# Band's rotation moved into the full attention; output projection with the context segment first and its norms one segment behind

## The diff under test

The nine operations of the band's rotation (per tile: partner by sine, itself by cosine, sum) leave the band's rows phase and are issued on VectorE in the second to fourth step of the loop over query blocks of the full attention. In the band's rows phase GpSimd rounds the second pair of queries and ScalarE evicts the transposed values last. In each attention phase the masks are rounded ahead of the table load. The output projection takes the context segment first and then two segments of 512 in both layers; the norms of a segment all run one segment behind, with the second sum of squares behind the seventh tile; what used to lie two segments behind is gone. Places in memory move accordingly, and the first upward weights are loaded and rounded later.

```diff
@@ -2300,12 +2303,35 @@
     def load_values(self, eng):
         eng.dma_start(self.v, self.k.rows[self.tiles[3]]).then_inc(self.k.v_ahead.sem, 16)
 
+    def rope(self, dve, n, i):
+
+        k, j = self.k, n - 2
+        if not 0 <= j < 3:
+            return
+        cos, sin = k.table[:, 3 * P:3 * P + SEQ], k.table[:, 3 * P + SEQ:]
+        x, swapped = self.x[j][:, 0:SEQ], self.swapped[j][:, 0:SEQ]
+        if i == 3:
+            dve.wait_ge(k.table_ahead.sem, k.table_ahead.at(16))
+            dve.wait_ge(k.swapped_ahead[j].sem, k.swapped_ahead[j].at(32))
+            dve.tensor_tensor(swapped, swapped, sin, ALU.mult).then_inc(k.sin_ahead.sem, 1)
+        elif i == 5:
+            dve.wait_ge(k.x_ahead[j].sem, k.x_ahead[j].at(16))
+            dve.tensor_tensor(x, x, cos, ALU.mult).then_inc(k.cos_ahead.sem, 1)
+        elif i == 8:
+            dve.wait_ge(k.sin_ahead.sem, k.sin_ahead.at(j + 1))
+            dve.wait_ge(k.cos_ahead.sem, k.cos_ahead.at(j + 1))
+            dve.tensor_tensor(x, x, swapped, ALU.add).then_inc(k.roped_ahead.sem, 1)
+
     def close(self):
...
@@ -2326,7 +2352,14 @@
         far_rows = [slice(HD * (1 - g), HD * (2 - g)) for g in range(2)]
         gains = (V_KNORM, V_QNORM, V_QNORM)
         swapped_gains = (V_KSWAP, V_QSWAP, V_QSWAP)
-        ready = roped if normed else added
+        ready = roped if normed else k.roped_ahead
+        hi_pool = k.mark("hi_pool")
+
+        def wait_rounded(eng, e, g):
+            if e and not normed:
+                eng.wait_ge(hi_pool.sem, hi_pool.at(1 + g))
+            else:
+                eng.wait_ge(hi_done.sem, hi_done.at(3 + 2 * e + g))
 
         with k.nc.Block() as block:
             @block.sync
@@ -2338,7 +2371,7 @@
                     sp.dma_start(KB[own_rows[g], g, :].bitcast(F32), KA[own_rows[g], g, :].bitcast(F32)).then_inc(dup_in.sem, 16)
                 for e in range(2):
                     for g in range(2):
-                        sp.wait_ge(hi_done.sem, hi_done.at(3 + 2 * e + g))
+                        wait_rounded(sp, e, g)
                         sp.dma_start(QA[far_rows[g], 2 * g + e, :].bitcast(F32),
                                      QA[own_rows[g], 2 * g + e, :].bitcast(F32)).then_inc(dup_in.sem, 16)
                 sp.wait_ge(dup_in.sem, dup_in.at(6 * 16))
...
@@ -2372,33 +2405,23 @@
                     square(2)
                     factor(1)
                     factor(2)
-                else:
-                    values()
                 act.wait_ge(ready.sem, ready.at(1))
                 for g in range(2):
                     act.activation(KA[own_rows[g], g, :], x[0][own_rows[g], :], ACT.Copy).then_inc(hi_done.sem, 1)
-                for e in range(2):
+                for e in range(2 if normed else 1):
                     act.wait_ge(ready.sem, ready.at(2 + e))
                     for g in range(2):
                         act.activation(QA[own_rows[g], 2 * g + e, :], x[1 + e][own_rows[g], :], ACT.Copy)\
                             .then_inc(hi_done.sem, 1)
-                if normed:
-                    values()
+                values()
 
             @block.vector
             def _(dve):
                 def partner(j):
                     dve.wait_ge(k.table_ahead.sem, k.table_ahead.at(16))
                     dve.wait_ge(k.swapped_ahead[j].sem, k.swapped_ahead[j].at(32))
-                    if normed:
...
@@ -2444,12 +2467,7 @@
                     rest_of_keys()
                     over_norm(2)
                 else:
-                    for j in range(3):
-                        partner(j)
-                        plain(j)
-                        together(j)
-                        if j == 1:
-                            rest_of_keys()
+                    rest_of_keys()
                 rest_of_queries(0)
                 rest_of_queries(1)
                 dve.wait_ge(lo_dve.sem, lo_dve.at(6))
...
@@ -2473,6 +2491,9 @@
                         pool.memset(KB[one + 32:one + 33, g, :].bitcast(F32), 1.0).then_inc(zero_done.sem, 1)
                     pool.wait_ge(zero_done.sem, zero_done.at(9))
                 else:
+                    pool.wait_ge(k.roped_ahead.sem, k.roped_ahead.at(3))
+                    for g in range(2):
+                        pool.tensor_copy(QA[own_rows[g], 2 * g + 1, :], x[2][own_rows[g], :]).then_inc(hi_pool.sem, 1)
...
@@ -2733,11 +2757,11 @@
                     act.wait_ge(log_done.sem, log_done.at(n + 1))
                     act.activation(share[:, n % 2, :], share[:, n % 2, :], ACT.Exp, scale=-1.0).then_inc(share_done.sem, 1)
 
-                act.preload_act_table_set("natural_log_exp_and_others")
                 act.activation(masks[:, 0, :], k.const(C_IDENT), ACT.Copy)
                 act.activation(masks[:, 1:3, :],
                                k.table[:, 0:3 * P].rearrange("p (m f) -> p m f", f=P)[:, 0:3:2, :], ACT.Copy)\
                     .then_inc(masks_in.sem, 1)
+                act.preload_act_table_set("natural_log_exp_and_others")
                 rows(0)
                 exponential(0, 0)
                 for n in range(count):
@@ -2816,6 +2840,8 @@
                             denominator(n - 1)
                         if n and i == 1:
                             output(n - 1)
+                        if ahead is not None:
+                            ahead.rope(dve, n, i)
                 denominator(count - 1)
                 output(count - 1)
                 dve.wait_ge(out_done.sem, out_done.at(count))
...
@@ -2981,18 +3007,14 @@
             .then_inc(sum2_done.sem, 1)
 
     def factor2_of(self, s):
-        w = self.segs[s][1]
-        if self.segs[1][1] == 512:
-            return self.acc1[:, 0, 256:256 + w] if s == 2 else self.r2[:, 0:w]
-        at = 256 * (s % 2)
-        return self.r2[:, at:at + w]
+        return self.r2[:, 0:self.segs[s][1]]
 
     def ln2(self, act, s):
         w = self.segs[s][1]
         sum2_done, ln2_done, h_done = (self.mark(m) for m in "sum2_done ln2_done h_done".split())
         act.wait_ge(sum2_done.sem, sum2_done.at(s + 1))
         if s:
-            act.wait_ge(h_done.sem, h_done.at(8 * max(s - 1, 1)))
+            act.wait_ge(h_done.sem, h_done.at(8 * s))
         act.activation(self.factor2_of(s), self.sums[1][:, 0:w], ACT.Ln, scale=1.0 / D_MODEL, bias=self.k.eps[:, 0:1])\
             .then_inc(ln2_done.sem, 1)
 
...
@@ -3055,14 +3064,14 @@
 def mix_out_ffn_phase(k, a, layer, n):
 
     with k.phase() as st:
-        hi_at = k.nc.sbuf_base - 4 * KD * T
         f = k.xT
-        segs = [(0, 512), (512, 512), (1024, n - 1024)] if n > SEQ else [(0, 512)] + [(lo, 256) for lo in range(512, n, 256)]
-        wide = segs[1][1] == 512
+        segs = ([(SEQ, n - SEQ)] if n > SEQ else []) + [(0, 512), (512, 512)]
         last = len(segs) - 1
         tiles = range(KD)
         orders = [list(tiles) if s % 2 == 0 else list(reversed(tiles)) for s in range(last + 1)]
...
@@ -3080,18 +3089,14 @@
             return k.nc.alloc_sbuf_tensor_at(f"{name}_{k.count}", shape, dt, offset=offset)
 
         factor = k.factor = over("factor", [P, T], k.factor_at)
-        mixed_even, mixed_odd = over("mixed_even", [P, KD, 512], at_g), over("mixed_odd", [P, KD, 256], at_g + 16384)
+        mixed_even = over("mixed_even", [P, KD, 512], at_g)
         odd_low = over("odd_low", [P, KD // 2, 512], at_g + 16384)
-
-        hi_plain = over("hi_plain", [P, KD, T], hi_at)
+        odd_high = [over("odd_4", [P, 2, 512], at_wu), over("odd_6", [P, 2, 512], at_wu_raw)]
 
         def mixed(s, t):
-            w = segs[s][1]
-            if s % 2 == 0:
-                return mixed_even[:, t, 0:w]
-            if not wide:
-                return mixed_odd[:, t, 0:w]
-            return odd_low[:, t, :] if t < KD // 2 else hi_plain[:, t, 0:512]
+            if (last - s) % 2 == 0:
+                return mixed_even[:, t, 0:segs[s][1]]
+            return odd_low[:, t, :] if t < KD // 2 else odd_high[t // 2 - 2][:, t % 2, :]
 
         w_more, more_raw = over("w_more", [P, KD, P], at_g + 24576, F32R), over("more_raw", [P, KD, P], at_g + 28672)
         more_lo = over("more_lo", [P, KD, P], at_g + 28672, F32R)
...
@@ -3192,7 +3197,7 @@
         def tensor_first_up(pe):
             pe.wait_ge(evicted.sem, evicted.at(end))
             for g, (lo, w) in enumerate(segs):
-                if g == last - 1:
+                if g == last:
                     ref.sum2(pe, last)
                 for s in range(2):
                     if g == 0:
...
@@ -3461,8 +3466,8 @@
                         sp.wait_ge(out_done.sem, out_done.at(before + 1))
                     if j:
                         sp.dma_start(w_raw[t % 4], a["w_out"][layer, t]).then_inc(w_in[t % 4].sem, 16)
-                    if j == 5:
-                        sp.dma_start(wu_raw[:, 0], a["w_up"][layer, 0]).then_inc(wu_in[0], 16)
+                sp.wait_ge(x_added.sem, x_added.at(8 * last))
```

(108 more changed lines are left out.)

2 lines of the change are left out of this document (removed).

## The program it belongs to

```python
def window_gqa(q_c, kv_c, q_l, kv_l, sink, cos, sin, with_ctx):
    ...
    k_l = apply_rope(split_heads(k_l, KV_HEADS), cos, sin)
    v_l = split_heads(v_l, KV_HEADS)
    q_l = apply_rope(split_heads(q_l, GROUP_HEADS), cos, sin)
    ...

def token_mixing(h_c, h_l, w_in, w_out, ...):
    ...
    a_c, a_l = gdn_mixer(...)
    b_c, b_l = global_gqa(...)
    c_c, c_l = window_gqa(...)
    d_c, d_l = hgrn_mixer(...)
    o_l = jnp.concatenate([a_l, b_l, c_l, d_l], axis=-1) @ w_out
    if not with_ctx:
        return None, o_l
    o_c = jnp.concatenate([a_c, b_c, c_c, d_c], axis=-1) @ w_out
    return o_c, o_l

def conv_ffn(h, w_up, conv_w, conv_b, w_down):
    u = dwconv_centered(h @ w_up, conv_w, conv_b)
    gate, val = jnp.split(u, 2, axis=-1)
    return (jax.nn.silu(gate) * val) @ w_down

    for layer in range(DEPTH):
        with_ctx = layer < DEPTH - 1
        ...
        x_l = x_l + mod_l[2] * rms_norm(o_l, norm_post_mix[layer])
        f_l = conv_ffn(modulate(rms_norm(x_l, norm_pre_ffn[layer]), mod_l[3], mod_l[4]),
                       ffn_w_up[layer], ffn_conv_w[layer], ffn_conv_b[layer], ffn_w_down[layer])
        x_l = x_l + mod_l[5] * rms_norm(f_l, norm_post_ffn[layer])
        if with_ctx:
            x_c = x_c + mod_c[2] * rms_norm(o_c, norm_post_mix[layer])
            f_c = conv_ffn(modulate(rms_norm(x_c, norm_pre_ffn[layer]), mod_c[3], mod_c[4]), ...)
            x_c = x_c + mod_c[5] * rms_norm(f_c, norm_post_ffn[layer])
```

## Where the time went without the edit

| what | us |
|---|---|
| time, median of three runs (lowest, highest) | 4406.19 (4400.8, 4410.82) |
| the profiled execution, its span | 4408.32, 4406.5 |
| TensorE matmul busy, VectorE, ScalarE, GpSimd | 3855.6, 1952.1, 1386.5, 1049.7 |
| band's rows, layer 0: first work, last work of VectorE | 814.01, 834.13 |
| in them, one rotation operation of VectorE, 128x1024 | 1.22 or 1.23 |
| in them, GpSimd's two memsets of the queries | 4.52 |
| band's attention, layer 0: first matmul, and its idle time before it | 836.63, 21.29 |
| output projection, layer 0: first matmul, then two matmuls 512 wide in a row | 1249.83; 1258.23 and 1258.45 |
| layer 0: first eviction of segment 1 | 1301.95 |
| output projection, layer 1: first matmul, first eviction of segment 1 | 3504.18, 3552.99 |
| TensorE waits for the second sum of squares, layers 0 and 1 | 9.8, 5.5 |
| TensorE waits for weights' rests in the stretch, layers 0 and 1 | 16.7, 19.0 |
| one 512-wide operation of VectorE in layer 1's refresh: scaling and rest | about 0.7 |

### Its profile

One profiled execution on the slowest core, in us unless ns is written; L12 is line 12 of the kernel. 1 busy time (PEld: TensorE's weight loads), 2 busy tenths in 40 slices (PEclk: granted clock), 3 DMA queues, 4 the chain that ended last, 5 costly groups with the idle time before them and its releaser, 6 DMA issues. The chain is left out here.

```text
span 4406.5 us, 80782 instructions
## 1 busy us (share of the span) xinstructions
PE 3855.6 (87%) x33188; PEld 3111.2 (71%) x33188; DVE 1952.1 (44%) x2824; ACT 1386.5 (31%) x1911; POOL 1049.7 (24%) x834
## 2 busy tenths in 40 slices
PE   6999559788887999999997999569789889999997
PEld 3888446567766888888885888346567677888885
DVE  3464753445547222332335244753445563233234
ACT  5121334353334212211216221434343333222223
POOL 1000510005511423322332000510026313334333
PEclk9999679799988999999998999679889999999998
DMA  4444130100022111111120334130100121111112
GB/s 188 162 156 163 70 119 1 30 28 4 4 75 77 44 43 33 38 34 38 38 81 19 129 118 149 54 115 1 30 29 4 49 78 58 50 46 47 48 48 95
DMA packets 72137, 285.78 MB, mean 65 GB/s; under 512 B 8000, under 2 KB 11328, under 8 KB 66880
## 3 DMA queue, kind: packets, MB, share of 16 engines
q1 hardware_dynamic: 55744, 201.53, 13.3%
q10 hardware_dynamic: 16128, 80.49, 5.0%
HBM read 226.67 MB, written 47.45 MB: 62 GB/s over the span
## 5 line engine op out<-in xcount | busy, mean ns | idle before, releaser
L3316 DVE SCALAR_TENSOR_TENSOR y<-ps,taps,y 128x1023 f32<-128x1023 f32 (+1 forms) x132 | 134.2, 1016 | 864.8 <-DVEq L3314 858.3
L497 PE MATMUL ps<-h_hi,wu_hi 128*128 128x512 f32 x1680 | 460.4, 372 | 9.5 <-PEq L3216 9.5
L497 PE MATMUL ps<-h_hi,wu_raw_rest 128*128 128x512 f32 x1680 | 459.7, 371 | 0.0
L497 PE MATMUL ps<-h_whole_rest,wu_hi 128*128 128x512 f32 x1680 | 459.1, 371 | 0.0
L3408 POOL TENSOR_TENSOR wu_raw_rest<-wu_raw,wu_hi 128x1024 fp32r<-128x1024 f32 x84 | 201.3, 2397 | 1030.5 <-POOLq L3407 1030.5
L497 PE MATMUL ps<-h_hi,w_hi 128*128 128x512 f32 (+1 forms) x1200 | 313.9, 366 | 34.3 <-PEq L493 34.3
L497 PEld LDWEIGHTS ps<-h_hi,wu_hi 128*128 128x128 f32 x1680 | 294.6, 189 | 65.8 <-issue 9.9
L497 PEld LDWEIGHTS ps<-h_hi,wu_raw_rest 128*128 128x128 f32 x1680 | 294.8, 188 | 56.3
L497 PEld LDWEIGHTS ps<-h_whole_rest,wu_hi 128*128 128x128 f32 x1680 | 294.2, 188 | 56.1
L497 PE MATMUL ps<-h_hi,w_raw_rest 128*128 128x512 f32 (+1 forms) x1200 | 312.5, 365 | 0.0
L497 PE MATMUL ps<-h_whole_rest,w_hi 128*128 128x512 f32 (+1 forms) x1200 | 312.4, 365 | 0.0
(11 more groups left out here) (413 smaller groups left out, 7609.3 us busy)
## 6 DMA issues: line engine op xcount, KB each, us to landing
wu_raw<-in_w_up_dram SPq DMA_DIRECT2D x88, 512.0 KB, 3.3
w_raw<-in_w_in_dram SPq DMA_DIRECT2D x54, 512.0 KB, 4.6
ada_w<-in_ada_rest_dram ACTq DMA_DIRECT2D x27, 1024.0 KB, 6.0
rows<-rows ACTq DMA_DIRECT2D x42, 640.0 KB, 4.8
wd_raw<-in_w_down_dram SPq DMA_DIRECT2D x40, 512.0 KB, 4.2
h_whole<-rows SPq DMA_DIRECT2D x24, 640.0 KB, 6.7
ada_w<-in_ada_rest_dram ACTq DMA_DIRECT2D x27, 512.0 KB, 5.0
wd_raw<-in_w_out_dram SPq DMA_DIRECT2D x16, 512.0 KB, 3.3
```

Of the source, the lines that this page charges most:

```text
L497: mm = pe.matmul(ps[:, lo:lo + width], w[a][:, t, :], rhs[b][:, t, lo:lo + width], start=(t == 0 and i == 0), stop=(t == n_k - 1 and i == 2))
L3316: dve.scalar_tensor_tensor(y[:, s, lo + 1:hi], ps[s][:, lo:hi - 1], k.taps[:, s, 0:1], y[:, s, lo + 1:hi], ALU.mult, ALU.add).then_inc(own ...
```

## Forecast, written ahead of the run

TensorE bounds the output projection but is starved by VectorE and ScalarE; VectorE alone ends the band's rows. Gains 19 + 5 + 11.5 + 12.5 = 48 us, less one or two for the moved rotation: 4,360 us, between 4,344 and 4,379.

## On the chip

The kernel now needs 1.1% less time.

The changed kernel takes 4357.6 us, median of four runs (4357.13 to 4359.85), against 4404.24 us of the kernel before in the same job. The ratio is 0.9888, 95% interval 0.9875 to 0.99. On a second chip it took 4359.12 us, ratio 0.9886 (0.9869 to 0.9902). The prediction of 4,360 us and its range hold.

The account below looks back on a forecast made before the run.

Parts of the forecast that it names:

- The rotation's place: Full attention, idle stretches between two maxima: the nine moved rotation operations should cost a microsecond or none.
- The table load: Start of each attention: the 1.28 us load leaves the way to the masks, about 5 us over four phases.
- The band's rows: Rows phase of the band: VectorE alone sets the end, some 10.5 us remain; gain about 9.5 us per layer, 19 in all.
- The projection: Output projection, both layers: earlier end less the longer tail, gains of 11.5 us (layer 0) and 12.5 us (layer 1).
- the tail: Last product to first centring: 43.5 us against 36 and 29, giving 7.5 and 14.5 us back.
- The stalls: Layer 0's output projection: 3 us of stall in the context segment and 3 in the last segment.
- The 19 us for layer 0: Layer 0's output projection: with the context first it ends 19 us sooner.
- the 47 us of a wide segment: Layer 1's output projection: one wide segment with 3 us of stall replaces two short ones, ending 27 us sooner.
- The other side: Last segment: exchanges take 9 us a tile, tails and stalls grow 25 us each, about 4,412 us; slower given 0.02.

## Afterwards

### Why the prediction was right, and where its terms missed

**The main cause.** The gain has two parts. Taking nine VectorE operations of 1.22 us out of the band's rows and putting the masks ahead of the table load gives about 22 us: with these alone the kernel took 4386.1 us against 4408.23 (ratio 0.9948). The rest is the output projection, and there it is the order and width of the segments: with the new schedule of the norms but the old segments the kernel took 4403.85 us (0.9992), the changed kernel 0.9886 to 0.9888. Beside layer 0's last segment of 256 tokens VectorE had 28.5 us of norms and weights' rests, and the products of eight tiles need 23.0 us there; they took 37.1 us. Beside a last segment of 512 it has 34.2 us, and the products need 43.5; they took 50.3, and 5.2 of the 6.8 lost are one wait for the chain of norms between VectorE and ScalarE and the slower tile behind it. Products of the projection went from 130.1 to 119.2 us in layer 0 and from 116.9 to 94.6 us in layer 1. In layer 0 both orders split the same sixteen weight tiles. In layer 1 two wide segments split twelve instead of sixteen; TensorE's 11.7 us of waits for such rests in mid projection are gone, and how much of the gain is fewer tiles and how much is the cover for the norms isn't known.

**The rotation's place.** Nine operations were to cost a microsecond or none inside the full attention. Right: the stage grew by 0.6 and 0.7 us.

**The table load.** About 5 us were expected over four attention phases. Right: the rows phases of the full attention are 1.3 and 1.4 us shorter to the masks, and in the band the load's 1.28 us lies behind them.

**The band's rows: the gain nearly right, the reason wrong.** VectorE was to set the end with 10.5 us of work, 9.5 us less a layer. The phase without the table load got 8.1 us shorter (20.7 to 12.6). The work took 11.5 us, because two subtractions took 4.10 us instead of 3.01 beside GpSimd's two casts. With the casts on ScalarE they took 3.00 us and VectorE was done 1.1 us sooner, yet the phase took the same 12.6 us: SyncE waits 4.4 us for the copies of the rounded queries to land. The forecast had no term for these copies. Six of them, of 320 KB each, keep the DMA engines busy 0.99 of the time for 7.5 us with the casts on either engine, at 229 GB/s. Before the change they were spread over the longer phase, and the same wait, then 3.0 us, ended within half a microsecond of VectorE's last operation and did not show.

The Trainium skill, page "SBUF — State Buffer", section "SBUF: two separate sides", says that VectorE and GpSimd share one pair of ports under an exclusive lock, which a VectorE operation with two SBUF inputs contends for against a GpSimd operation that reads SBUF. By that rule the trace agrees: the casts read SBUF until 816.13, and the first of the two subtractions, which began at 814.88, took 2.58 us, the second, behind the casts, 1.49; without the casts the two took 3.00.

**The projection: 11.5 and 12.5 us expected, 14.1 and 12.5 measured.** The forecast put the projection's end 19 and 27 us sooner, which is 122.5 and 97.4 us behind the first rounding; the last products came at 121.8 and 97.5. It put the centring 43.5 us behind them; it came 41.3 and 43.6 us behind. The ends for the new kernel thus hold. What failed is the split: the old times it was set against, 1388 and 3626 us, are last evictions, which lay 8.4 and 4.6 us behind the last products, since ScalarE had other work ahead of them. From product to product the projection got 10.9 and 22.3 us shorter, not 19 and 27, and from product to centring the tail changed by -2.9 us in layer 0 and +9.8 us in layer 1, not by +7.5 and +14.5. That mistake cancels in the sum, as the same old time ends one term and begins the other. In layer 0 a wait of 5.2 us for the first sum instead of 9.8 for the second makes up for the wider last chain. The stalls were sized at 3 us for the context segment and 3 for the last: the first lost 1.4 us (24.4 against eight tiles of 2.88), the last, from 1305.0 to 1355.3, lost 6.8 us against 43.5, 3.2 of them in the wait for the second sum and 2.0 in the slower tile behind it. Layer 1's last segment lost 5.0 us (48.5 against 43.5).

**Where luck helped.** The 19 us for layer 0 do not come out of the terms given for them: 43 us for the old last segment, less 22 for the new first one and two stalls of 3, is 15. In layer 1 the 47 us of a wide segment were counted from the first eviction of the old one, by which one tile of 2.9 us was already done, and this made up for a stall that was 2 us too small. The parts of the sum that missed lie on both sides: the band's rows gave 16.2 us and not 19, layer 0's projection 14.1 and not 11.5, and 4.5 us came from stages that had no term.

**Which part of it mattered.** Bringing all the norms of a segment one segment behind was no gain in layer 1: with the old schedule and two 512-wide segments its stage took 141.8 us, as long as in the changed kernel. Under the old segments the new schedule made the stages 6.5 and 9.1 us longer than before the change.

**What the sum left out.** From the first centring on, layer 0 got 2.9 us shorter and layer 1 1.6 us, which the forecast does not have. Their cause is open. It is not TensorE's wait for the next upward weights, though that went from 4.8 and 4.7 us to 2.1 and 2.2: the product behind it starts 7.3 to 7.4 us behind the centring before and after the change, in both layers. And the rotation's 22 us by the runs are 20 when the differences of its stages are added.

**The other side**, a time of 4,412 us if VectorE and ScalarE needed 9 us a tile in the last segment, did not come about: with both norms in one 512-wide segment the evictions followed each other at 5.0 to 7.6 us, and only the last at 9.0.

**What stays open.** Layer 0 was not run with the context first and the old schedule, which needs other memory places. So how much of its 14 us is the order and how much the schedule on top of it isn't known. Known is that the schedule on the old order loses 6.5 us there. Each stage was read from one trace of a kernel; two of the changed kernel differ by 0.2 us in layer 0's projection and by 1.4 in layer 1's, and the stages between the band and the projection, whose code is the same, lie up to 5 us apart over the traces of the kernels with the moved rotation.

### What to carry to other kernels

Give the widest piece of work the widest cover. When side work on a finished segment runs beside the next one's products, first its busy time has to fit (28.5 us of VectorE did not fit beside 23 us of products) and then its latency (34.2 us beside 43.5 still left a wait of 3.2 us), so short segments belong first and not last. When engines trail behind TensorE, measure a tail from the last product and not from the last eviction. Before shortening the engine that seems to end a phase, look at what else ends within a microsecond of it: here the landing of the copies took over at once, and the DMA engines' busy share of 0.99 told that they were the next limit.

### What the runs showed of the hardware

With GpSimd's casts beside them, two subtractions of VectorE took 4.10 us, and 3.00 us with the casts on ScalarE. Something like it appears at the end of the projection. VectorE's timeline, three and then one scaling of 512 elements in layer 0's last segment:

```profile
1351.86 4.99 DVE L3029 SCALAR_TENSOR_TENSOR h_whole<-xT,mods,r 128x512 f32<-128x512 f32 x3
...
1357.43 0.74 DVE L3029 SCALAR_TENSOR_TENSOR h_whole<-xT,mods,r 128x512 f32<-128x512 f32 x1
```

GpSimd's, in the same stretch:

```profile
1349.01 2.37 POOL L3705 TENSOR_TENSOR wu_raw_rest<-wu_raw,wu_hi 128x1024 fp32r<-128x1024 f32 x1 [0.18 <-POOLq L3704]
...
1353.01 2.62 POOL L3705 TENSOR_TENSOR wu_raw_rest<-wu_raw,wu_hi 128x1024 fp32r<-128x1024 f32 x1 [0.18 <-POOLq L3704]
```

Three scalings take 4.99 us where one takes 0.74 and follows the last at about 0.66; GpSimd's subtractions of the upward weights run beside them. That this is the same contention is argued from the overlap; no run took these weights away.

The table load took 1.28 us here, and the first rounding of the masks began 0.01 us behind it before the change (834.67 and 835.96 us). By this the four moved loads are worth 5 us. The Trainium skill, page "ScalarE: Activation LUTs", section "What ACT_TABLE_LOAD costs", gives about 1283 ns for the load itself, and the trace agrees; with a drain of about 1380 ns it gives about 2.66 us for a switch to a different set, and no such drain stands between the load and the rounding here.
